# Five down rows of the first expert loaded during routing, and norms and modulation reads in another order, in a two-layer decoder step

### What is the reference?

```python
def layer_forward(x, c, ...):
    mod = jax.nn.silu(c) @ w_ada_l + b_ada_l
    sh1, sc1, gt1, sh2, sc2, gt2 = [t[:, None, :] for t in jnp.split(mod, 6, axis=-1)]
    h = rms_norm(x, g_mix_l) * (1 + sc1) + sh1
    q, k, v, u, g = in_proj(h, w_in_l, q_norm_l, k_norm_l)
    ...                                     # attention and pooling, gated and merged
    x = x + gt1 * (merged @ w_out_l)
    h2 = rms_norm(x, g_ffn_l) * (1 + sc2) + sh2
    f = swiglu(h2, *ffn_w) if layer % 2 == 0 else moe_swiglu(h2, *ffn_w)
    x = x + gt2 * f

def moe_swiglu(h, w_router, wg, wu, wd):
    logits = (h @ w_router).astype(F32)
    top_v, top_i = lax.top_k(logits, TOP_K)
    probs = jax.nn.softmax(top_v, axis=-1)
    comb = jnp.sum(jax.nn.one_hot(top_i, N_EXPERTS) * probs[..., None], axis=-2)
    for e in range(N_EXPERTS):
        out = out + comb[..., e:e + 1] * swiglu(h, wg[e], wu[e], wd[e])
```

### Which lines change?

The SyncE queue issues down rows 2 to 6 of the first body ahead of the gate and up pages of step (0, 2), which is before routing is known. Rows 0 and 1 follow at step (0, 6), and rows 7 to 13 are issued at steps (1, 0) to (1, 3) in place of (1, 4) to (1, 7). All later bodies are as they were. In each norm the eight sample columns are scaled and shifted behind the first 256-column chunk in place of ahead of it, and TensorE waits for them. Three modulation pages move ahead of the sums of squares in each layer (a fourth to a later place in layer 1), the state sums move from projections 3 and 5 to 6 and 8, and the second modulation read of each layer goes ahead of `past_scores(1)`.

```diff
-        STATE_AT = (3, 5)
+        STATE_AT = (6, 8)
         DOWN_PAGES = ((0, 2), (2, 2), (4, 2), (6, 1), (7, 2), (9, 2), (11, 2), (13, 1))
+        FIRST_DOWN = DOWN_PAGES[1:4]
...
             for r in range(DC // 2):
+                if r == 2:
+                    for i, n in FIRST_DOWN:
+                        down_rows_in(0, i, n)
                 gate_up_pages(0, r)
...
                     for r in range(DC):
                         if m < TURNS and (m or r >= DC // 2):
                             gate_up_pages(m, r)
-                        if m:
+                        if m == 0 and r == DC - 2:
+                            down_rows_in(0, *DOWN_PAGES[0])
+                        if m == 1 and r < len(FIRST_DOWN):
+                            down_rows_in(0, *DOWN_PAGES[4 + r])
+                        if m == 1 and r == len(FIRST_DOWN):
+                            down_rows_in(0, *DOWN_PAGES[7])
+                        if m > 1:
                             i, n = DOWN_PAGES[r]
                             down_rows_in(m - 1, i, n)
...
                 if l:
                     for n in range(16, 24):
                         modulation(1, n, 0)
+                    for n in range(32, 35):
+                        modulation(1, n, 1)
                     sums(2)
                     for n in range(24, 32):
                         modulation(1, n, 0)
+                    modulation(1, 35, 1)
...
+                if l == 0:
+                    for n in range(3):
+                        modulation(1, n, 7)
                 sums(2 * l + 1)
                 if l == 0:
-                    for n in range(16):
+                    for n in range(3, 16):
                         modulation(1, n, 7)
...
-                step(dve.tensor_tensor(hT[:, :, S:T], xT[:, :, S:T], inv[:, S:T].unsqueeze(1).broadcast_to([P, DC, NS]), ALU.mult))
-                step(dve.tensor_tensor(hT[:, :, S:T], hT[:, :, S:T], gain[:, :, 1:NC], ALU.mult))
-                step(dve.tensor_tensor(hT[:, :, S:T], hT[:, :, S:T], sh[:, :, 1:NC], ALU.add))
                 for c in range(DC):
                     dve.scalar_tensor_tensor(out=hT[:, c, 0:S], in0=xT[:, c, 0:S], scalar=gain[:, c, 0:1], in1=inv[:, 0:S],
                                              op0=ALU.mult, op1=ALU.mult).then_inc(s.h_scaled, 1)
+                    if c == 0:
+                        step(dve.tensor_tensor(hT[:, :, S:T], xT[:, :, S:T], inv[:, S:T].unsqueeze(1).broadcast_to([P, DC, NS]),
+                                               ALU.mult))
+                        step(dve.tensor_tensor(hT[:, :, S:T], hT[:, :, S:T], gain[:, :, 1:NC], ALU.mult))
+                        dve.tensor_tensor(hT[:, :, S:T], hT[:, :, S:T], sh[:, :, 1:NC], ALU.add).then_inc(s.h_scaled, 1)
...
                     if i == 15:
                         past_scores(0)
+                        late_vectors()
                         past_scores(1)
```

More of the change, by code:

```diff
@@ L299, in build @@
         V_AT = (27, 29)
-        STATE_AT = (3, 5)
+        STATE_AT = (6, 8)
         DOWN_PAGES = ((0, 2), (2, 2), (4, 2), (6, 1), (7, 2), (9, 2), (11, 2), (13, 1))
+        FIRST_DOWN = DOWN_PAGES[1:4]
         DOWN_ROWS = ((0, 1), (2, 3), (4, 5), (6,), (7, 8), (9, 10), (11,), (12, 13))
         PAIRED = ("z", "branch", "out")
-        SUM_BANK = (1, 3, 1, 7)
+        SUM_BANK = (1, 3, 7, 7)
         BIAS_BANK = (6, 7, 1, 5)
@@ L318, in later_ada @@
         def later_ada(l, i):
-            first, last = ((16, 48), (32, 40))[l]
+            first, last = ((16, 48), (36, 40))[l]
             return range(first + 2 * (i - 1), min(first + 2 * (i + 1), last)) if i % 2 else range(0)
@@ L328, in layer_pages @@
             else:
-                for n in range(16, 32):
+                for n in (*range(16, 24), *range(32, 35), *range(24, 32), 35):
                     yield ada_page(l, n)
@@ L375, in freed, with samples_scaled @@
             return n + (2 if stream[n][0][0] in PAIRED and n % 2 == 0 else 1)
+        def samples_scaled(n):
+            return (DC + 1) * n + 2
         def used_up(kind, l, i):
@@ L641, in _ @@
                     sp.wait_ge(page_in[eslot[2 * k]], landed[eslot[2 * k]] + 16)
+                for i, _ in FIRST_DOWN:
+                    sp.wait_ge(page_in[eslot[2 * DC + i]], landed[eslot[2 * DC + i]] + 16)
                 with sp.Fori(0, E) as e:
@@ L812, in norm @@
                 for c in range(DC):
-                    act.wait_ge(s.h_scaled, DC * n + c + 1)
+                    act.wait_ge(s.h_scaled, samples_scaled(n) - 1 if c == 0 else samples_scaled(n) + c)
                     act.activation(hT[:, c, 0:S], hT[:, c, 0:S], ACT.Identity, bias=shift[:, c, 0:1], scale=1.0).then_inc(s.h_ready, 1)
@@ L1017, in column @@
             def column(out, w, x, ready=None):
+                if ready is not None:
+                    pe.wait_ge(s.h_scaled, samples_scaled(ready // DC))
                 for c in range(DC):
@@ L1106, in z @@
                     for c in range(DC):
+                        if i == 0 and c == 0:
+                            pe.wait_ge(s.h_scaled, samples_scaled(2 * l))
                         if i == 0:
@@ L1362, in _ @@
             pe.wait_ge(s.tok_out, 6)
+            pe.wait_ge(s.h_scaled, samples_scaled(2 * LAYERS - 1))
             for c in range(4):
@@ L1572, in _ @@
                                 if j == 0:
-                                    pe.wait_ge(page_in[at], n * 16 + (landed[at] + 16))
+                                    pe.wait_ge(page_in[at], n * 16 + (landed[at] + (32 if i in [first for first, _ in FIRST_DOWN] else 16)))
                                 mm = pe.matmul(bank[4 + j % 4][:, 0:T], wide(at)[:, j * P:(j + 1) * P], FFN["act"][:, i, :],
@@ L1849, in _, with late_vectors @@
                 spare = ATT["prob"].rearrange("p a b -> p (a b)")[:, 0:512]
+                def late_vectors():
+                    if l == 0:
+                        dve.wait_ge(s.lam_exp, 1)
+                        for n in range(LAYERS):
+                            step(dve.tensor_tensor(neglam[:, n:n + 1], lam[:, 2 * n + 1:2 * n + 2], lam[:, 2 * n:2 * n + 1], ALU.subtract))
+                            step(dve.tensor_scalar(neglam[:, n:n + 1], neglam[:, n:n + 1], -LAM_INIT[n], None, ALU.add))
+                    step(dve.scalar_tensor_tensor(out=comb_m[:, :], in0=const("comb_b", 64), scalar=neglam[0:64, l:l + 1],
+                                                  in1=const("comb_a", 64), op0=ALU.mult, op1=ALU.add))
+                    if l:
+                        read_mod(l, 1, 32, 39, spare[:, 0:S], 8).then_inc(s.mod_out, 1)
+                    else:
+                        read_mod(l, 1, 32, 47, spare).then_inc(s.mod_out, 1)
                 for i in range(ZC):
@@ L1853, in _ @@
                         read_state(STATE_AT.index(i))
-                    if l == 0 and i == 4:
+                    if l == 0 and i == 7:
                         lam_sums()
```

### What did one profiled run look like?

How to read it: one execution, slowest core, us unless ns; L and a number is a source line. 1 busy time by engine, 2 the same in 40 slices (tenths; PEclk the granted TensorE clock), 3 DMA queues, 4 the chain that set the end, 5 groups by cost and what they waited for, 6 DMA issues and landing times.

```text
span 1643.6 us, 34513 instructions
## 1 busy us (share of the span) xinstructions
PE 1601.4 (97%) x15756; PEld 1002.9 (61%) x15756; DVE 414.5 (25%) x877; ACT 150.2 (9%) x364; POOL 69.6 (4%) x118
## 2 busy tenths in 40 slices
PE   7999999999999999999999999999999999999997
PEld 3778887888886888863444444444554555555544
DVE  4468353101103794441111001100110011011132
ACT  2102301000002112130000000000000000000000
POOL 1111500000000010001000000000000000000010
PEclk8999999999999999999999999999999999999999
DMA  9998878564348877348999999999999999999995
GB/s 364 365 374 303 284 255 258 163 201 145 123 159 285 272 256 230 128 134 343 404 418 418 404 417 404 418 418 404 418 416 404 412 393 418 418 399 418 411 386 186
DMA packets 188920, 535.14 MB, mean 326 GB/s; under 512 B 13047, under 2 KB 113189, under 8 KB 175970
## 3 DMA queue, kind: packets, MB, share of 16 engines
q1 hardware_dynamic: 173298, 497.20, 79.9%
q0 software_dynamic: 8768, 28.96, 5.0%
q10 hardware_dynamic: 6704, 6.72, 1.3%
HBM read 517.47 MB, written 15.82 MB: 324 GB/s over the span
## 4 chain that ended last, share of the span: by engine, by line
PE 81%; DMA 12%; DVE 4%; SPq 1%; issue 1%; ACT 0%; POOL 0%; DVEq 0%
PE bank L1465 30%; PE bank L1486 14%; PE bank L1109 11%; PE bank L1022 10%; DMA ring<-in_w_exp_up 9%; PE bank L1322 5%; PE bank L1298 3%; PE bank L1286 2%; PE bank L1030 1%; DMA ring<-in_w_ada 1%; DVE inv L1922 1%; DMA w_route<-in_w_router 1%; PE bank L1273 1%; SPq L591 1%; PE bank L1124 1%
## 5 line engine op out<-in xcount | busy, mean ns | idle before, releaser
L1465 PE MATMUL bank<-ring,area 128*32 128x448 f32 x3072 | 302.9, 539 | 3.5 <-DMA ring<-in_w_exp_up 3.2
L1465 PE MATMUL bank<-ring,xT 128*32 128x448 f32 x3072 | 301.7, 539 | 3.6 <-DMA ring<-in_w_exp_up 3.4
L1109 PE MATMUL bank<-hT,ring 128*128 128x264 f32 x1024 | 239.3, 389 | 0.8 <-ACT hT L814 0.8
L1486 PE MATMUL bank<-area 128*32 128x256 f32 x3840 | 227.8, 379 | 1.2 <-issue 1.0
L1109 PEld LDWEIGHTS bank<-hT,ring 128*128 128x128 f32 x1024 | 193.4, 191 | 36.4 <-issue 4.5
L1465 PEld LDWEIGHTS bank<-ring,area 128*32 128x32 f32 x3072 | 109.8, 110 | 165.0 <-issue 157.8
L1465 PEld LDWEIGHTS bank<-ring,xT 128*32 128x32 f32 x3072 | 111.0, 110 | 162.6 <-issue 154.7
L1486 PEld LDWEIGHTS bank<-area 128*32 128x32 f32 x3840 | 139.2, 110 | 100.0 <-issue 44.3
L496 DVE TENSOR_TENSOR area<-bank,area 128x448 f32<-128x448 f32 x48 | 45.9, 956 | 577.5 <-ACT area L981 577.5
L1022 PE MATMUL bank<-hT,ring 128*128 128x264 f32 x704 | 157.4, 386 | 0.0
L1022 PEld LDWEIGHTS bank<-hT,ring 128*128 128x128 f32 x704 | 133.7, 190 | 23.2 <-issue 0.4
(11 more groups left out here) (314 smaller groups left out, 882.1 us busy)
## 6 DMA issues: line engine op xcount, KB each, us to landing
ring<-in_w_exp_gate SPq DMA_DIRECT2D x128, 896.0 KB, 18.2
ring<-in_w_exp_up SPq DMA_DIRECT2D x128, 896.0 KB, 20.0
area<-in_w_exp_down SPq DMA_DIRECT2D x64, 1024.0 KB, 18.3
ring<-in_w_ada SPq DMA_DIRECT2D x96, 512.0 KB, 10.4
ring<-in_w_in SPq DMA_DIRECT2D x32, 1024.0 KB, 12.5
ring<-in_w_exp_down SPq DMA_DIRECT2D x32, 1024.0 KB
area<-in_w_exp_down SPq DMA_DIRECT2D x32, 512.0 KB
ring<-in_w_ff_gate SPq DMA_DIRECT2D x22, 512.0 KB, 7.3
```

The lines of the kernel that those rows point to most:

```text
L1109: mm = pe.matmul(bank[b][:, 0:T], w[:, c, :], hT[:, c, :], start=(c == 0), stop=(c == DC - 1))
L1465: mm = pe.matmul(bank[t + 3 * half][32 * g:32 * g + 32, 0:SLICE], tokens[:, t, 32 * r:32 * r + 32], w[half][:, SLICE * g:SLICE * (g + 1)], ...
L1486: mm = pe.matmul(bank[6 + t // 2][32 * q:32 * q + 32, (t % 2) * S:(t % 2 + 1) * S], FFN["actT"][:, m % 2, t, 32 * i:32 * i + 32], wide(at) ...
```

### How fast was the old version?

| what | before |
|---|---|
| time, median of 3 | 1641.35 us |
| the profiled execution's own time | 1645.29 us, span 1643.6 us |
| TensorE matmul busy | 1601.4 us (97%) |
| granted TensorE clock, mean | 0.996 |
| HBM rate, 740 to 794 us | 357 GB/s |
| HBM rate, 794 to 848 us | 411 GB/s |
| HBM rate, 1499 to 1553 us | 412 GB/s |
| one gate and up step with two down rows, TensorE | 7.1 us (4.5 and 2.6) |
| one such step's transfers | 2 x 896 KB and 1024 KB |
| median from issue to landing of a gate or up page, whole kernel | 18.2 and 20.0 us |

### Faster or slower?

The kernel now needs 2.7% more time.

The changed kernel takes 1685.6 us (median of 4 runs, 1684.97 to 1690.55) against 1641.29 us before (median of 4), ratio 1.0273, 95% interval [1.0254, 1.0292]: 2.7% slower, 1.6 us above the top of the predicted range. The profiled execution took 1684.97 us, with a span of 1683.3 us and a mean granted clock of 0.984 (0.996 before). Traces are single executions, and the runs of one kernel scatter by several microseconds (before: 1636 to 1646 us in all its runs), so small differences are taken from medians.

A forecast was written before the change was run, and what follows sets the result against it. The prediction took TensorE and the DMA engines as both full in the expert stage. It added 36 us of waits to 1641.4 us and subtracted 6 us of gains: 1671 us, range 1659 to 1684.

The forecast's parts named there:

- Four waits, 36 us: Expert stage, steps (1, 1) to (1, 4): TensorE waits for late pages, three times 9.4 us and once 8.1 us.
- A lower granted clock after the waits could stretch these steps.: Expert steps behind the four waits: a possible slowdown above the sum, given no size.
- Idle moments of the norms and waits removed, worth 6 us: Norms, modulation, state sums: pages fill sum-of-squares waits (2.8 us, about again), state sums 2.2, earlier read up to 2.6; counted 6.
- Late waits of 6.6 us: Expert stage behind step (1, 4): TensorE's late waits, 6.6 us, stay about the same since DMA is full there.

### Why was the prediction right in its main term and too low in its sum?

The main cause of the measured outcome is the order of one DMA queue. With the changed kernel's down rows 7 to 13 issued four steps later again, and nothing else altered, the time fell from 1685.6 to 1640.0 us; with this queue part alone put into the kernel before, it rose from 1641.6 to 1685.0 us. The SyncE queue waits in program order. The change issued rows 7 to 13 at steps (1, 0) to (1, 3), each with a wait for rows that TensorE uses only behind the gate and up pages of that very step, and ahead of the pages of the next. So the queue issued nothing for 23.5 us and then ran in step with TensorE, which waited four times for pages, 36.5 us in sum. The DMA engines moved 0 GB/s from 802 to 810 us, with the queue held by the rows' wait: once that wait had ended, with the down rows issued at 811.97 us, the gate and up pages went out right behind, at 812.34 and 812.82 us. The Trainium skill, in "DMA: Bandwidth & Descriptors", section "Anatomy of one DMA", says that any semaphore wait happens on the issuing sequencer before dispatch, not in the DMA engines; the trace agrees. The prediction had this mechanism, but it says that with the early load the queue must issue rows 7 and 8 there: the kernel does, and need not, as the 1640.0 us with the early load kept show.

The measured time lies 14.6 us above the predicted 1671 us, because two terms of the sum failed, of about the same size: the lower clock behind the waits, which stood at nothing, and the gain of the norm, modulation and state part, which was a loss.

Point by point:

- **Four waits, 36 us.** Predicted as three of 9.4 and one of 8.1 us, from 2816 KB at 411 GB/s and the 2.4 us that a lone page took beyond its transfer; measured 9.28, 9.28, 9.25 and 8.70 us, 36.5 in sum. Right, with the last wait 0.6 us longer than its term.
- **"A lower granted clock after the waits could stretch these steps."** It stood outside the sum, at nothing; it did so by 8.9 us, and this is one of the two steps that failed. Behind each wait of 9 us the same 48 matmuls took 6.1 to 7.4 us in place of 4.7, at a mean granted clock of 0.65 to 0.78 over the step, so partly at 1.2 and partly at 2.4 GHz. With unused matmuls filling the waits they took 4.72 us at 1.00, and the stretch of the four waits was 7.0 us shorter; the median of the whole kernel fell by 4.0 us, to 1681.6, which its scatter doesn't set apart from the changed kernel's. In "TensorE: Matmul & The Clock Gate", section "HAM oscillation", the Trainium skill describes a loop in which each DMA wait leaves the next tile's matmuls cold; by that page the cost belongs to every one of the four waits, and the trace agrees.
- **Idle moments of the norms and waits removed, worth 6 us.** This is the other step that failed. The terms named for it add up to about 10 us, and 6 was counted without a reason. The norm, modulation and state part by itself cost 4.0 us (1645.55 against 1641.56 us), which is 10 us off. TensorE did get to the norm ahead of layer 1 5.2 us earlier. But four modulation pages (2 MB) now stood in the queue ahead of the first projection page (the fourth of them too, though its matmuls come behind the sums of squares), TensorE waited 4.8 us for it, and the first two projections took 10.0 us in place of 7.4 at a lower clock. The four pages moved alone cost 5.5 us; without them the part made 1639.11 us against 1640.14, no difference that can be told from zero. The earlier modulation read removed its wait of 2.6 us, but about as much came back: TensorE then waited for a VectorE copy that had moved behind the read, for 2.3 us here. That wait, of 2.3 to 3.1 us, is in all five kernels with the earlier read and in none of the three without it; the read wasn't tried alone. Only TensorE's idle time had been read there, and not what the DMA engines had to deliver by the time it was filled.
- **Late waits of 6.6 us "stay about as they are".** They shrank to 2.3 us in the trace. All four kernels with the early load have 2.3 to 3.8 us of such late waits, and the four without it 5.6 to 7.0 us. Where the queue isn't held, the early load is worth 5.6 us (1639.98 us with it, 1645.55 without, both with the same norm and modulation part). So the preload had a value that the sum set to nothing.

Together, by the trace: 36.5 + 8.9 - 4.3 of late waits, with TensorE reaching the experts 0.6 us earlier, is 40.5 us, against 39.7 us between the two spans. By medians it is 44.3 us: the profiled execution of the kernel before lay 4 us above its median, and that of the changed kernel near its own. Against the prediction, the waits were 0.5 us longer, the clock cost 8.9 and the norm, modulation and state part was 10.0 us worse, while the early load gave back 5.6 us: 13.8 of the 14.6 us. These come partly from single traces and partly from medians that scatter by several microseconds, so that the sum comes so close is partly luck.

### What carries over to other kernels?

Where one queue issues transfers of two streams in program order, check for each wait what the consumer must have done by then, and whether the pages behind that wait are needed for it to get there: moving a load earlier in the queue moves its wait earlier too. Price each wait of TensorE at the clock as well: here 36.5 us of waits cost 45.4 in the trace. And before idle time is filled with work that needs its own pages, count the bytes that then stand ahead of the next page on the path. The early load itself was sound: kept, with the later rows issued where they were before, it took 5.6 us off a kernel that was otherwise the same.

### What did the runs show of the hardware?

- Waits of about 9 us each with some 9 us of work between them kept TensorE's mean granted clock at 0.74 from 790 to 860 us. After the last of them the clock was back to 1.00 by 864 us (1.00 from 864 to 900 us).
- A shorter wait had the same effect: behind 4.6 to 4.8 us of idle time the granted clock was 0.50, the lower level (1.2 GHz), from 515 to 520 us with the whole change and from 520 to 525 us with the four modulation pages moved alone, and 32 matmuls of 264 columns took 9.8 to 10.0 us in place of 7.4.
- Three transfers issued together on an empty queue (1024 and 2 x 896 KB) had all landed 9.1 us after the first issue (793.12 to about 802.2 us), which is the 7.0 us of the full rate and 2.1 us more; a lone 896 KB page took 4.6 us before.
